# Gate and beta rows kept apart, differences ahead of the taps, and the block inverse cut into six pieces

**Trace summary.** One profiled execution on the slowest core, in us unless ns is written; L12 is line 12 of the kernel. 1 busy time (PEld: TensorE's weight loads), 2 busy tenths in 40 slices (PEclk: granted clock), 3 DMA queues, 4 the chain that ended last, 5 costly groups with the idle time before them and its releaser, 6 DMA issues.

```text
span 405.4 us, 6468 instructions; the slowest of 8 cores (397.3 to 405.4 us)
## 1 busy us (share of the span) xinstructions
PE 382.5 (94%) x2497; PEld 324.8 (80%) x2497; DVE 282.9 (70%) x423; ACT 245.2 (60%) x348; POOL 115.7 (29%) x98
## 2 busy tenths in 40 slices
PE   0899999998999889999899999999999999999996
PEld 0587688787888878988799888898776888888895
DVE  2695667596587566888822266675569999999881
ACT  3785685787767873434331334335586997697750
POOL 6020442349657812222251383402240000000000
PEclk9999999999999999999999999999999999999999
DMA  7970800564465304324067994311699999999921
GB/s 172 330 229 2 225 36 1 42 170 74 104 128 140 63 15 155 106 103 157 5 179 155 283 321 165 123 53 53 221 305 333 331 328 337 300 325 335 339 114 52
DMA packets 34959, 70.07 MB, mean 173 GB/s; under 512 B 16560, under 2 KB 16752, under 8 KB 34928
## 3 DMA queue, kind: packets, MB, share of 16 engines
q1 hardware_dynamic: 34784, 69.64, 58.1%
q10 hardware_dynamic: 144, 0.00, 0.0%
HBM read 67.51 MB, written 2.13 MB: 172 GB/s over the span
## 4 chain that ended last, share of the span: by engine, by line
PE 61%; DVE 14%; DMA 10%; ACT 7%; POOL 4%; issue 3%; SPq 1%; DVEq 0%; ACTq 0%
PE ps L484 24%; PE ps L1483 14%; DMA BR<-gate_table 6%; PE ps L1498 4%; DVE YB L1161 3%; DMA XT<-x_cols 3%; DVE TMP L1158 3%; POOL EX L658 2%; DVE DD L1138 2%; PE ps L1709 2%; PE ps L1698 2%; PE ps L1643 1%; PE ps L1657 1%; PE ps L1687 1%; PE ps L1668 1%
## 5 line engine op out<-in xcount | busy, mean ns | idle before, releaser
L1483 PE MATMUL ps<-HT,SPLIT_B 128*128 128x512 f32 (+2 forms) x768 | 154.4, 358 | 11.3 <-DVE HT L1015 11.3
L1483 PEld LDWEIGHTS ps<-HT,SPLIT_B 128*128 128x128 f32 x768 | 129.9, 190 | 29.7 <-issue 11.7
L474 POOL TENSOR_TENSOR SPLIT_B<-RAW_B,SPLIT_B 128x1024 fp32r<-128x1024 f32 x16 | 38.4, 2400 | 92.6 <-ACT SPLIT_B L469 92.6
L484 PE MATMUL ps<-SPLIT_X,H2T 128*128 128x512 f32 (+1 forms) x204 | 45.6, 378 | 0.0
L484 PEld LDWEIGHTS ps<-SPLIT_X,H2T 128*128 128x128 f32 x204 | 36.5, 188 | 7.3 <-issue 0.3
L469 ACT ACTIVATE SPLIT_B<-RAW_B 128x1024 fp32r<-128x1024 f32 (+1 forms) x24 | 25.2, 1051 | 10.3 <-DMA RAW_B<-units 9.9
L474 DVE TENSOR_TENSOR SPLIT_X<-RAW_Y,SPLIT_X 128x1024 fp32r<-128x1024 f32 x24 | 28.2, 1221 | 0.2 <-ACT SPLIT_X L469 0.2
L882 ACT ACTIVATE PT<-ps 128x512 f32<-128x512 f32 (+1 forms) x16 | 6.1, 434 | 31.6 <-PE ps L1657 31.6
L469 ACT ACTIVATE SPLIT_X<-RAW_Y 128x1024 fp32r<-128x1024 f32 x24 | 24.1, 1053 | 1.2 <-PE ps L484 0.9
L484 PE MATMUL ps<-SPLIT_X,HIDT 128*128 128x512 f32 x96 | 24.0, 395 | 0.0
L1498 PE MATMUL ps<-HO,RAW_B 128*128 128x128 f32 (+1 forms) x192 | 23.9, 277 | 0.0
(11 more groups left out here) (238 smaller groups left out, 695.9 us busy)
## 6 DMA issues: line engine op xcount, KB each, us to landing
RAW_B<-units SPq DMA_DIRECT2D x53, 512.0 KB, 10.1
RAW_Y<-units SPq DMA_DIRECT2D x32, 512.0 KB, 11.8
RAW_X<-units SPq DMA_DIRECT2D x16, 512.0 KB, 11.6
XT<-x_cols SPq DMA_DIRECT2D x8, 512.0 KB, 13.2
BIAS<-bias_rows SPq DMA_DIRECT2D x8, 320.0 KB, 9.0
GR<-gate_table SPq DMA_DIRECT2D x8, 256.0 KB, 6.6
BR<-gate_table SPq DMA_DIRECT2D x8, 256.0 KB, 7.6
blocks<-NL SPq DMA_DIRECT2D x32, 16.0 KB, 1.8
```

Source lines behind the costliest of these rows:

```text
L474: eng.tensor_tensor(split(j, 1)[:, cols], raw(j)[:, cols], split(j, 0)[:, cols].bitcast(F32), ALU.subtract).then_inc(lo_pool if lo_on_pool ...
L484: mm = pe.matmul(o, left(part), right(other)[:, n * o.shape[-1]:(n + 1) * o.shape[-1]], start=(first and part == 0 and other == 0), stop=( ...
L1483: mm = pe.matmul(ps[:, bank, col:col + (m1 - m0) * P].rearrange("p (m c) -> p m c", c=P), split(t, part)[:, tokens(k)], HT[:, m0:m1, other ...
```

**Starting point.**

- time, median of 2 runs: 405.66 us (405.56 to 405.77)
- the profiled execution's own time: 407.13 us
- its span on the slowest core (core 1; the others 397.3 to 404.1): 405.4 us
- PE (TensorE) busy: 382.5 us, 94%
- DVE (VectorE) busy: 282.9 us, 70%
- ACT (ScalarE) busy: 245.2 us, 60%
- POOL (GpSimd) busy: 115.7 us, 29%
- chain that ended last: PE 61%, DVE 14%, DMA 10%, ACT 7%
- of it, DMA of BR from the table: 6%
- granted TensorE clock on core 1: 1.000

**Task.**

```python
beta = jax.nn.sigmoid(beta_logit)
g = -jnp.exp(a_log) * jax.nn.softplus(alpha_logit + dt_bias)
gc = cumsum(g within a chunk)                       # "gates"
gdiff = gc[..., :, None] - gc[..., None, :]         # the differences
decay = where(tri_incl, exp(gdiff), 0)
L = where(tri_strict, einsum('bhnid,bhnjd->bhnij', k * beta, k) * decay, 0)
sol = triangular_solve(eye + L, [v * beta, k * beta * exp(gc)])
```

**Modification.** Gates of all 8 tiles and betas of four stay in SBUF: the gates of tiles 2 to 7 and two more tiles of betas lie in the room of UT, which GpSimd now clears in unit 13 and not at the start. Gates and betas count on semaphores of their own. The loads are issued at other units, and the gate loads no longer wait for the work on earlier tiles. For the third and fourth pair, the differences come ahead of the taps in VectorE's order. The inverse has its steps in six pieces of 8, 6, 5, 5, 5 and 2 (before: 8, 7, 7, 5, 4), the last a unit later. The sums of the DeltaNet queries stand at K step 4 of unit 21, before at step 1.

```diff
-ROWS_AT = {PAIR_UNIT[0] + 1: PAIR_UNIT[0], PAIR_UNIT[1] + 2: PAIR_UNIT[1], ...}
+GATES_AT = {PAIR_UNIT[0] + 1: (0,), PAIR_UNIT[0] + 2: (1,), PAIR_UNIT[0] + 3: (2, 3)}
+BETAS_AT = {PAIR_UNIT[0] + 1: (0,), PAIR_UNIT[0] + 2: (1,), PAIR_UNIT[0] + 4: (2,), PAIR_UNIT[0] + 5: (3,)}
...
-SOLVE_AT = {SOLVE_FROM: (0, 8), SOLVE_FROM + 2: (8, 15), SOLVE_FROM + 4: (15, 22), SOLVE_FROM + 6: (22, 27),
-            SOLVE_FROM + 7: (27, BLOCK - 1)}
+SOLVE_AT = {SOLVE_FROM: (0, 8), SOLVE_FROM + 2: (8, 14), SOLVE_FROM + 4: (14, 19), SOLVE_FROM + 6: (19, 24),
+            SOLVE_FROM + 7: (24, 29), SOLVE_FROM + 8: (29, BLOCK - 1)}
...
+            [("pad_g", [P, 20, T], F32), ("GRX", [P, NT - 2, NHD, P], F32), ("BRX", [P, 2, NHD, P], F32)],
...
+        def gates_of(m):
+            return GR[:, m, :, :] if m < 2 else GRX[:, m - 2, :, :]
+        def betas_of(m):
+            return (BR if m // 2 % 2 == 0 else BRX)[:, m % 2, :, :]
+        def gates_ready(eng, m):
+            eng.wait_ge(x_in[m], 32)
+        BETAS_IN = ((betas_in[0], 0), (betas_in[1], 0), (gate_in, 16), (gain_in, 32))
...
-            def rows_load(sp, m):
-                ge(sp, S["sub"], NHD * (m - 1))
-                ge(sp, S["gx"], m - 1)
-                for a, tile in enumerate((GR, BR)):
-                    sp.dma_start(flat(tile[:, m % 2, :, :]), ...).then_inc(rows_in[m % 2], 16)
+            def gates_load(sp, pair):
+                for m in (2 * pair, 2 * pair + 1):
+                    row_load(sp, m, 0, gates_of(m)).then_inc(x_in[m], 16)
+            def betas_load(sp, pair):
+                ge(sp, S["gx"], 2 * pair - 2)
+                for m in (2 * pair, 2 * pair + 1):
+                    row_load(sp, m, 1, betas_of(m)).then_inc(BETAS_IN[pair][0], 16)
...
+                        sp.wait_ge(S["zero"], 1)
                         diag_load(sp, UT, solved, S["ut_in"])
...
-                pool.memset(UT[:, :, :, :], 0.0).then_inc(S["zero"], 1)
-                pool.wait_ge(S["zero"], 1)
...
             def pre_pool(pool, pair):
+                if pair:
+                    pool.wait_ge(BETAS_IN[pair[0] // 2][0], BETAS_IN[pair[0] // 2][1] + 32)
...
                     pre_pool(pool, pair_at(t + 2))
+                    if t == FIRST["K"] + 1:
+                        pool.wait_ge(S["sub"], NHD * NT)
+                        pool.wait_ge(S["ex"], NT)
+                        pool.wait_ge(S["gx"], NT)
+                        pool.memset(UT[:, :, :, :], 0.0).then_inc(S["zero"], 1)
...
             def pre_sub(dve, m):
-                dve.wait_ge(rows_in[m % 2], 32 * (m // 2 + 1))
+                gates_ready(dve, m)
...
                     if t == FIRST["DV"]:
                         side_end(dve, t - 1)
+                    if t > FIRST["DV"]:
+                        for m in pair_at(t + 2):
+                            pre_sub(dve, m)
...
                     if KINDS[t] in CONVS:
                         conv_taps(dve, t)
...
-                        pre_sub(dve, m)
+                        if t <= FIRST["DV"]:
+                            pre_sub(dve, m)
...
-                if t == FIRST["V"] + 1 and k == 1:
+                if t == FIRST["V"] + 1 and k == 4:
                     own_sums(pe, 2)
```

More of the change, by code:

```diff
@@ L149 @@
 PAIR_UNIT = tuple(range(FIRST["DV"] + 1, FIRST["DV"] + 1 + NT // 2))
-ROWS_AT = {PAIR_UNIT[0] + 1: PAIR_UNIT[0], PAIR_UNIT[1] + 2: PAIR_UNIT[1], PAIR_UNIT[2] + 2: PAIR_UNIT[2],
-           PAIR_UNIT[3] + 2: PAIR_UNIT[3]}
+GATES_AT = {PAIR_UNIT[0] + 1: (0,), PAIR_UNIT[0] + 2: (1,), PAIR_UNIT[0] + 3: (2, 3)}
+BETAS_AT = {PAIR_UNIT[0] + 1: (0,), PAIR_UNIT[0] + 2: (1,), PAIR_UNIT[0] + 4: (2,), PAIR_UNIT[0] + 5: (3,)}
 QUERY_UNIT = FIRST["Z"]
 SOLVE_FROM = FIRST["K"] + 1
-SOLVE_AT = {SOLVE_FROM: (0, 8), SOLVE_FROM + 2: (8, 15), SOLVE_FROM + 4: (15, 22), SOLVE_FROM + 6: (22, 27),
-            SOLVE_FROM + 7: (27, BLOCK - 1)}
+SOLVE_AT = {SOLVE_FROM: (0, 8), SOLVE_FROM + 2: (8, 14), SOLVE_FROM + 4: (14, 19), SOLVE_FROM + 6: (19, 24),
+            SOLVE_FROM + 7: (24, 29), SOLVE_FROM + 8: (29, BLOCK - 1)}
 SOLVED_AT = FIRST["Z"]
@@ L258, in hymba_block @@
             [("RAW_X", [P, RAW_EXT, D], F32), ("SPLIT_X", [P, SPLIT_EXT, 2, D], F32R)])
-        dn = ((DK, DV, KN, NL, GR, BR, DD, EX, UT), early, squares, solve_l, tt_l, late) = overlapped(
+        dn = ((DK, DV, KN, NL, GR, BR, DD, EX, UT), rows_l, early, squares, solve_l, tt_l, late) = overlapped(
             "region_dn", 6 * 4 * T,
@@ L277, in hymba_block @@
              ("RAW_Y", [P, RAW_LATE, D], F32)])
+        GRX, BRX = rows_l[1:]
         XT, SQX, SQ_SUM, tri, gate_raw, gate_w, folded = early[1:]
@@ L294, in hymba_block @@
         gain_in, gate_in, gain_ffn_in, x2_in = sem("gain_in"), sem("gate_in"), sem("gain_ffn_in"), sem("x2_in")
-        x_in = [sem(f"x_in{k}") for k in range(KT)]
+        x_in = [sem(f"x_and_gates_in{k}") for k in range(KT)]
         const_step, consts, mask_step = sem("const_step"), sem("consts"), sem("mask_step")
@@ L304, in hymba_block @@
         G = {n: sem("gate_" + n) for n in ("parts", "mm", "copied", "turned", "act", "dve", "cum", "rows", "table")}
-        rows_in = [sem("dn_rows_in0"), sem("dn_rows_in1")]
+        betas_in = [sem("dn_betas_in0"), sem("dn_betas_in1")]
         S = {n: sem("dn_" + n) for n in
@@ L488, in hymba_block, with row_load @@
         with nc.Block() as block:
-            def rows_load(sp, m):
-                ge(sp, S["sub"], NHD * (m - 1))
-                ge(sp, S["gx"], m - 1)
-                for a, tile in enumerate((GR, BR)):
-                    sp.dma_start(flat(tile[:, m % 2, :, :]),
-                                 gate_table[a, m * NHD:(m + 1) * NHD, :].rearrange("r c -> (r c)").partition_broadcast(P)
-                                 ).then_inc(rows_in[m % 2], 16)
+            def row_load(sp, m, a, to):
+                return sp.dma_start(flat(to), gate_table[a, m * NHD:(m + 1) * NHD, :].rearrange("r c -> (r c)").partition_broadcast(P))
+            def gates_load(sp, pair):
[5 more added lines that the diff above has]
+                    row_load(sp, m, 1, betas_of(m)).then_inc(BETAS_IN[pair][0], 16)
             def blocks_store(sp, m):
@@ L553, in _ @@
                         sp.wait_ge(G["table"], 16)
-                    for m in pair_at(ROWS_AT.get(j, -1)):
-                        rows_load(sp, m)
+                    for pair in GATES_AT.get(j, ()):
+                        gates_load(sp, pair)
+                    for pair in BETAS_AT.get(j, ()):
+                        betas_load(sp, pair)
                     if j == SOLVED_AT:
@@ L649, in pre_pool @@
             def pre_pool(pool, pair):
+                if pair:
+                    pool.wait_ge(BETAS_IN[pair[0] // 2][0], BETAS_IN[pair[0] // 2][1] + 32)
                 for m in pair:
                     pool.wait_ge(S["dec"], m + 1)
-                    pool.tensor_tensor(NL[:, m, :, :], DD[:, m % 2, :, :], BR[:, m % 2, :, :], ALU.mult).then_inc(S["db"], 1)
+                    pool.tensor_tensor(NL[:, m, :, :], DD[:, m % 2, :, :], betas_of(m), ALU.mult).then_inc(S["db"], 1)
                 for m in pair:
@@ L657, in pre_pool @@
                         pool.wait_ge(S["kept"], 1)
-                    pool.tensor_tensor(EX[:, m % 2, :, :], EX[:, m % 2, :, :], BR[:, m % 2, :, :], ALU.mult).then_inc(S["gx"], 1)
+                    pool.tensor_tensor(EX[:, m % 2, :, :], EX[:, m % 2, :, :], betas_of(m), ALU.mult).then_inc(S["gx"], 1)
                 for m in pair:
@@ L838, in pre_exp @@
             def pre_exp(act, m):
-                act.wait_ge(rows_in[m % 2], 32 * (m // 2 + 1))
+                gates_ready(act, m)
                 ge(act, S["kn"], m - 1)
-                act.activation(EX[:, m % 2, :, :], GR[:, m % 2, :, :], ACT.Exp).then_inc(S["ex"], 1)
+                act.activation(EX[:, m % 2, :, :], gates_of(m), ACT.Exp).then_inc(S["ex"], 1)
                 act.wait_ge(S["sub"], NHD * (m + 1))
@@ L1137, in pre_sub @@
                 for h in range(NHD):
-                    dve.scalar_tensor_tensor(out=DD[:, m % 2, h, :], in0=GR[:, m % 2, h, :], scalar=gcum[:, m, h:h + 1],
+                    dve.scalar_tensor_tensor(out=DD[:, m % 2, h, :], in0=gates_of(m)[:, h, :], scalar=gcum[:, m, h:h + 1],
                                              in1=causal[:, :], op0=ALU.subtract, op1=ALU.add).then_inc(S["sub"], 1)
```

**Forecast.** TensorE, busy 382.5 of 405.4 us, was taken as the bound; removable waits of 1.8 + 1.5 + 1.2 + 0.4 = 4.9 us, with 0.4 us kept back, gave 401.2 us, range 398.8 to 404.6 eight times in ten.

**Outcome.** Slower: a run takes 5.7% more time than it did.

The changed kernel takes 428.92 us (median of 11 executions, 425.44 to 431.76); the kernel before took 405.84 us beside it. The ratio is 1.0566 (95% interval 1.0524 to 1.0608).

The account below looks back on a forecast made before the run.

Parts of the forecast that it names:

- some 2.5 us closer to the merge: End of the inverse, one unit later: its copy, ending at 201.8 us, moves this much nearer the first merge at 221.9.
- kept 0.4 us back: Allowance for the later inverse: the two stores, clearing of TT and reloads should still fit before the first merge.
- its way to the other side: UT clearing and bunched row loads delay VectorE and weights; inverse slips 6 us or more, first merge waits for TT: 407 us.
- the 2.87 us in which VectorE waited for the first tap: VectorE's idle time before ScalarE's first tap; differences, no longer waiting for BR (1.33 us at 103.83), were to fill it.
- both engines 2 to 4 us earlier: VectorE and ScalarE by the fourth V convolution: more than the waits on key scaling (1.5) and NL (1.2).
- The wait on NL: TensorE's wait of 1.2 us on NL, forecast to vanish because VectorE and ScalarE would run earlier.
- the waits that go away: TensorE waits between 60 and 235 us: 1.8, 1.5 and 1.2 us whole, 0.4 of the 1.0; sum 4.9 us.
- the query sums: TensorE's 1.8 us wait, forecast to go: sums three K steps later, two inverse steps leave the stretch before the last convolution.
- the key scaling: TensorE's 1.5 us wait, forecast to go because VectorE and ScalarE would run 2 to 4 us earlier.
- that on the key norm: TensorE's first wait, 1.0 us: only some 0.4 us expected to go, since those differences stay behind the taps.
- The four waits, 5.5 us: All TensorE waits between 60 and 235 us, where the change acts: 1.8, 1.5, 1.2 and 1.0 us.

**Why the prediction was wrong.**

The forecast was 401.2 us, 4.5 us faster; the kernel took 428.9, 5.7% slower.

**Main cause: TT, a tile of the inverse that goes through HBM and back, reaches the first merge on TensorE late, and TensorE then runs at half its clock.** The forecast let the copy that ends the inverse move "some 2.5 us closer to the merge", said that the stores, the clearing of TT and the reloads behind it "should still fit, with little left", and kept 0.4 us back. This is the step that failed, in two sizes.

First, the copy came 6.5 us closer. With the sixth piece VectorE waits 1.7 us for TensorE's first transpose of V and scales that unit (0.8 us) before the last two steps, and the copy falls beside a GpSimd operation: 3.30 us in place of 1.12. It ended 5.9 us after that transpose (212.5 and 206.6), where it had ended 0.6 us before it (201.8 and 202.4). Second, the chain from the copy to the last landing of TT took 24.4 us, not 17.2: the stores landed after 6.4 us in place of 4.0, and the last load took 8.4 us in place of 3.3. There had been 2.9 us to spare, so TT was late by 6.5 + 7.2 - 2.9 = 10.8 us. That is what TensorE lost there on the slowest core: its last transpose of V came 4.3 us later than in the kernel before, the merge 15.1. The late copy alone is enough to make TensorE wait: on the core with the shortest chain, 17.0 us, it still waited 2.7 us for TT. Why the transfers took longer on other cores was not tested.

Then the work from the merge to the attention scores took 16.8 us, not 9.75, another 7.0. With TT made early (12 of 31 inverse steps left out, TT cleared and loaded a unit sooner) and nothing else changed, the kernel took 411.8 us: 17.1 of the 23 us went, beside the 10.8 + 7.0 that the trace has at this place. With the differences back behind the taps and TT left late it still took 420.2 us.

The gap between the copy and the merge, 20.1 us in the kernel before, looked like slack, but 17.2 us of it were taken: 9.0 us until the first load of TT went out, 5.0 until the last did, and 3.3 for that one to land. The rows that would have told were the issues and landings of TT, which the forecast did not use. It named the late TT as its way to the other side, but asked for an inverse late by 6 us and more for 407 us, and priced no fall of the clock.

The Trainium skill, page "TensorE: Matmul & The Clock Gate", section "HAM oscillation — how this bites in real kernels", says that a wait for DMA can drop TensorE to its half rate, so that the next work starts cold. The trace agrees: the granted clock was 0.54 in the 17 us behind a stretch in which TensorE worked 1.67 of 12 us.

**Second cause: the differences of the gates, put ahead of the taps, do not fit into VectorE's idle time.** The forecast let them fill the 2.87 us in which VectorE waited for the first tap, and expected both engines 2 to 4 us earlier. The inverse began 6.8 us later instead (162.5 and 155.8). Eight differences took 8.98 and 7.68 us there, against 2.2 us behind the taps, because GpSimd was multiplying EX, KN and the weights' low part at that moment. With four tiles' EX and KN products left out the same differences, in the same place, took 3.15 and 2.18 us. The wait on NL grew from 1.2 to 6.7 us. With TT early, the kernel took 411.8 us with the differences ahead of the taps and 403.1 with them behind: 8.7 us. With TT late the same step was worth as much, 428.9 and 420.2 us, so the two losses are separate and add up.

The Trainium skill, page "SBUF — State Buffer", section "SBUF: two separate sides", says that VectorE with two SBUF inputs and a GpSimd operation that reads SBUF share one pair of ports as an exclusive lock. By that rule the taps, which read PSUM and one SBUF tile, should not be held up, and the trace agrees: in the kernel before three taps took 3.91 us while GpSimd formed KN, and in the changed kernel 3.90 us while GpSimd stood still.

**Right, but smaller: the waits that go away.** The waits for the query sums and the key scaling vanished, and that on the key norm fell to 0.7 us. For the key scaling this was in part luck in the changed kernel: the engines were not earlier, TensorE was later as well. With TT early and the differences behind the taps the kernel took 403.1 us, beside 405.5: a gain of 2.4, not 4.5 us, and with part of the inverse left out. The four waits, 5.5 us, were read on one core. The next slowest core of the kernel before (404.1 us) had only 2.2 and 0.7 of them, and the two fastest (397.3 and 397.6 us) at most 0.7, so the slowest core of eight could hardly gain as much. The largest wait left on the slowest core then stands at the start of the kernel, which the change does not touch: 13.1 us for the inputs of the first matmuls, where six of the other cores wait 8.6 to 11.6. That this is why the gain is smaller was not tested.

**What stays open.** With the differences behind the taps, the inverse in its five old pieces and the rest of the change kept, six cores took 397.7 to 401.1 us, but two still waited 4.3 and 4.9 us for TT and set the time. On these two the copy ended 1.4 and 2.1 us after the first transpose of V, and the chain from it to the last landing of TT took 22.2 us, on the other six 15.7 to 19.1. Why the transfers took longer there was not settled.

**What to carry to other kernels.**

Before a step is moved later, add up the whole chain behind it to its reader: the last copy, the store, the clearing, the issue of the loads and their landing; of a gap of 20.1 us only 2.9 were free here, and the same chain took 7.2 us longer when it ran later. Before work is put into an engine's idle time, see what the other engine that reads SBUF does in that time. Price the clock with a wait of TensorE: here the work behind 10.8 us of waiting ran at the lower clock and cost 7.0 us more.

**What the runs showed of the hardware that was not expected.**

- Eight differences of 128x128 took 2.18 us alone and up to 8.98 us beside back-to-back GpSimd products, ending within 1 us of the last product.
- A copy of 128x1024 from SBUF to SBUF took 1.09 to 1.16 us while GpSimd stood still and 3.28 to 3.30 us when it began 0.1 us after a GpSimd operation of 2.4 us.
- A shorter hole lowers the clock too: at the end of a wait of 3.56 us for NL (at 119.7 us) the granted clock was 0.66 from 119 to 124 us, and the eight transposes behind the wait took 1.97 us in place of 1.03.
